# Rebuilding the tail of an encoder block, and splitting merge and output operands eight chunks sooner

**Profiler page.** One profiled execution on the slowest core, in us unless ns is written; L12 is line 12 of the kernel. 1 busy time (PEld: TensorE's weight loads), 2 busy tenths in 40 slices (PEclk: granted clock), 3 DMA queues, 4 the chain that ended last, 5 costly groups with the idle time before them and its releaser, 6 DMA issues.

```text
span 1900.4 us, 28871 instructions
## 1 busy us (share of the span) xinstructions
PE 1813.7 (95%) x12231; PEld 1163.6 (61%) x12231; DVE 902.1 (47%) x1495; ACT 535.3 (28%) x876; POOL 77.3 (4%) x52
## 2 busy tenths in 40 slices
PE   7999999999999999999899999999999999999995
PEld 7978998987777777878743444433444433444331
DVE  6865567655646776665422332323332323323234
ACT  5653343533445665444410000000000000000001
POOL 0011020020200000100000000000000000000000
PEclk9999999999999999999999999999999999999997
DMA  6533433333333447757599999999999999999994
GB/s 237 183 128 112 134 108 117 133 112 112 112 123 123 155 151 254 266 181 267 217 374 421 421 421 421 421 421 421 421 421 421 421 421 421 421 421 421 421 421 187
DMA packets 127996, 539.80 MB, mean 284 GB/s; under 512 B 15601, under 2 KB 15867, under 8 KB 78075
## 3 DMA queue, kind: packets, MB, share of 16 engines
q1 hardware_dynamic: 127595, 537.92, 72.1%
q10 hardware_dynamic: 272, 0.01, 0.0%
HBM read 535.80 MB, written 2.10 MB: 283 GB/s over the span
## 4 chain that ended last, share of the span: by engine, by line
PE 44%; DMA 4%; DVE 2%; issue 0%; SPq 0%; ACT 0%; DVEq 0%; ACTq 0%
PE banks L1026 22%; PE banks L1050 10%; PE banks L1012 6%; DMA arena<-in_w_exp_up_dram 4%; PE banks L1065 4%; DVE arena L1841 1%; PE banks L1035 1%; PE banks L998 0%; PE banks L977 0%; DVE arena L1898 0%; SPq L547 0%; DVE arena L1890 0%; DVE late L1832 0%; PE banks L981 0%; DVE arena L1732 0%
## 5 line engine op out<-in xcount | busy, mean ns | idle before, releaser
L659 PE MATMUL banks<-rounded 128*128 128x256 f32 (+1 forms) x1280 | 448.7, 351 | 9.9 <-DVE rounded L1452 6.3
L1452 DVE TENSOR_TENSOR rounded<-arena,rounded 128x512 fp32r<-128x512 f32 x480 | 335.8, 720 | 212.8 <-ACT rounded L1166 209.8
L660 PE MATMUL banks<-rounded 128*128 128x256 f32 (+1 forms) x1280 | 434.7, 340 | 0.0
L661 PE MATMUL banks<-rounded 128*128 128x256 f32 (+1 forms) x1280 | 434.2, 339 | 0.0
L1166 ACT ACTIVATE rounded<-arena 128x512 fp32r<-128x512 f32 x480 | 296.5, 630 | 387.5 <-PE banks L661 384.7
L1026 PE MATMUL banks<-arena 128*64 128x512 f32 x1400 | 369.0, 600 | 3.8 <-DMA arena<-in_w_exp_up_dram 2.9
L1841 DVE SCALAR_TENSOR_TENSOR arena<-banks,arena 128x512 f32<-128x512 f32 x256 | 192.0, 750 | 226.0 <-PE banks L1065 211.9
L659 PEld LDWEIGHTS banks<-rounded 128*128 128x128 f32 x1280 | 245.7, 192 | 46.2 <-issue 13.1
L661 PEld LDWEIGHTS banks<-rounded 128*128 128x128 f32 x1280 | 245.9, 192 | 26.7
L660 PEld LDWEIGHTS banks<-rounded 128*128 128x128 f32 x1280 | 246.3, 192 | 22.9
L1026 PEld LDWEIGHTS banks<-arena 128*64 128x64 f32 x1400 | 109.0, 137 | 184.8 <-issue 183.2
(11 more groups left out here) (262 smaller groups left out, 1175.0 us busy)
## 6 DMA issues: line engine op xcount, KB each, us to landing
arena<-in_w_exp_down_dram SPq DMA_DIRECT2D x89, 1024.0 KB, 26.4
arena<-in_w_in_dram SPq DMA_DIRECT2D x88, 1024.0 KB, 4.9
arena<-in_w_exp_up_dram SPq DMA_DIRECT2D x88, 1024.0 KB, 24.8
arena<-in_w_exp_gate_dram SPq DMA_DIRECT2D x87, 1024.0 KB, 25.9
upper<-in_w_exp_gate_dram SPq DMA_DIRECT2D x41, 1024.0 KB, 26.0
upper<-in_w_exp_up_dram SPq DMA_DIRECT2D x40, 1024.0 KB, 26.0
upper<-in_w_exp_down_dram SPq DMA_DIRECT2D x39, 1024.0 KB, 26.3
arena<-in_w_out_dram SPq DMA_DIRECT2D x16, 1024.0 KB, 5.3
```

Source lines behind the costliest of these rows:

```text
L659: mm(out, lh, rh, start=first, stop=False, skip_group_check=True)
L660: mm(out, lh, rl, start=False, stop=False, skip_group_check=True)
L661: return mm(out, ll, rh, start=False, stop=final, skip_group_check=True)
L1452: tt_(low, unit(m // 4)[:, m % 4, :], high.bitcast(F32), ALU.subtract).then_inc(split_l, 1)
```

**Starting point.**

- median of three runs: 1903.7 us (1903.11 to 1904.48)
- profiled execution: 1902.19 us, span 1900.4 us
- TensorE busy: 1813.7 us (95%), mean granted clock 0.984
- VectorE, ScalarE, GpSimd busy: 902.1, 535.3, 77.3 us
- HBM read: 535.8 MB, 283 GB/s over the span

**Computes.**

```python
def reference(...):
    h = rms_norm(x, g_mix)
    x = x + token_mixers(h, ...)
    h = rms_norm(x, g_ffn)
    x = x + hier_moe(h, ...)
    return rms_norm(x, g_final)

# end of token_mixers
    merged = (sigmoid(gate_a) * (y_a @ w_branch_a)
              + sigmoid(gate_d) * (y_d @ w_branch_d))
    return merged @ w_out

# hier_moe: each token uses 2 of 32 experts
    hid = silu(einsum("td,edf->tef", t, w_gate)) * einsum("td,edf->tef", t, w_up)
    y = einsum("tef,efd->td", hid * combine[..., None], w_down)
```

**Patch.** The rows of the last expert are scattered through eight banks in four pairs, with each pair waiting for its own half of the rows; ScalarE squares each block after its add; GpSimd multiplies the left half of x by the final gain, ScalarE scales that half by the inverse root, and VectorE does the right half. In the merge, y_a is split eight chunks ahead of M0. The first four eighths of the output operand are split before chunk O0 is used, with the feed of weight chunks cut around them; two transposes of TensorE move from chunks 4 and 6 to chunks 1 and 5 of the output product. Declarations of semaphores and of scratch, and the branch for overfull experts, are left out of this diff.

```diff
+LAST_PAIRS = [(0, 0, (7, 3)), (1, 0, (0, 1)), (0, 1, (2, 4)), (1, 1, (5, 6))]
+Y_EARLY = (len(BLOCKS) - 1, KC // 2 - 3)
...
# SyncE: stores
             for t in range(TT):
-                for u in range(2):
-                    sp.wait_ge(fin_dve, FINAL_ROWS - 3 + 2 * t + u)
+                for u, ready in enumerate((left_out, right_out)):
+                    sp.wait_ge(ready, t + 1)
...
# TensorE
                     if k == 0:
                         pe.wait_ge(m_split_l, c // 2 + 1)
-                        if c in (4, 6):
-                            turn_merged(c // 2)
+                        if c in (1, 5):
+                            turn_merged(2 + c // 5)
...
+                    if signal and jj == 0:
+                        last.then_inc(last_y, 1)
...
-            for pair in range(4):
-                scatter(NE - 1, pair)
+            pe.wait_ge(ws_ready, NE // 2)
+            pe.wait_ge(gather_read, 2 * NE)
+            pe.wait_ge(added, 8 * (NE - 1))
+            for t, jj, pair_banks in LAST_PAIRS:
+                pe.wait_ge(y_low_in, 2 * NE - 1 + jj)
+                for i, y in enumerate((rows_high, rows_low)):
+                    for g in range(2):
+                        rows = slice(64 * g, 64 * g + 64)
+                        last = mm(bank(pair_banks[g]), ws[rows, (NE - 1) % 2, t, :], y[rows, jj, :], start=(i == 0), stop=(i == 1))
+                        if i:
+                            last.then_inc(scatter_done, 1)
...
# ScalarE
+                    if (i, s) == Y_EARLY:
+                        act.wait_ge(chunk_used, M0 - KC // 2)
+                        y_high(0)
...
             act.wait_ge(chunk_used, M0)
-            y_high(0)
+            y_high(1)
             block_end(len(BLOCKS) - 1)
-            y_high(1)
-            feed(O0 + LEAD - 1)
-            act.wait_ge(chunk_used, O0)
+            feed(O0 - 1)
             for k in range(8):
-                if k == 1:
-                    feed(O0 + LEAD)
+                if k == 2:
+                    feed(O0 + 1)
+                if k == 4:
+                    feed(O0 + LEAD - 1)
+                    act.wait_ge(chunk_used, O0)
+                if k == 5:
+                    feed(O0 + LEAD + 1)
                 act.wait_ge(merged_turned, k // 2 + 1)
...
             act_(nlam, one_c, ACT.Sqrt)
-            act.wait_ge(added, 8 * NE)
+            act.wait_ge(scatter_done, 8 * (NE - 1))
+            act.wait_ge(last_y, 1)
+            act_(rows_high[:, 0, :], bank(5), ACT.Copy).then_inc(y_high_in, 1)
+            act.wait_ge(weights_used, used_by("down", NE - 1, 3))
+            act_(rows_high[:, 1, :], bank(6), ACT.Copy).then_inc(y_high_in, 1)
...
+            n = 8 * (NE - 1)
+            for t, jj, _ in LAST_PAIRS:
+                for g in range(2):
+                    n += 1
+                    act.wait_ge(added, n)
+                    k = 2 * jj + g
+                    act_(junk, x_sb[:, t, NB * k:NB * k + NB], ACT.Square, accum_out=ss_part[:, t, k:k + 1]).then_inc(squared, 1)
+                    act.wait_ge(squared, n - 8 * (NE - 1))
             act.wait_ge(fin_dve, 1)
-            act_(junk[0], x_sb[:, 0, :], ACT.Square, accum_out=fin_ss[:, 0:1]).then_inc(fin_act, 1)
-            act.wait_ge(fin_act, 1)
+            act_(fin_ss, fin_ss, ACT.Sqrt, bias=eps_c[:, 0:1], scale=1.0 / D).then_inc(fin_root, 1)
             act.wait_ge(fin_dve, 2)
-            act_(fin_ss, fin_ss, ACT.Sqrt, bias=eps_c[:, 0:1], scale=1.0 / D).then_inc(fin_act, 1)
+            for t in range(TT):
+                act.wait_ge(x_scaled_in, 2 * t + 2)
+                act_(x_sb[:, t, 0:D // 2], x_scaled[:, t, :], ACT.Copy, scale=fin_ss[:, t:t + 1]).then_inc(left_out, 1)
...
# GpSimd
+            for k in range(4):
+                t, c = k // 2, slice(NB * (k % 2), NB * (k % 2) + NB)
+                pool.wait_ge(added, 8 * (NE - 1) + k + 1)
+                tt_(x_scaled[:, t, c], x_sb[:, t, c], g_last[:, c], ALU.mult).then_inc(x_scaled_in, 1)
...
# VectorE
+                    if (i, s) == Y_EARLY:
+                        y_low(0)
...
-                    feed(n + LEAD - (n == O0))
+                    if n == O0:
+                        feed(O0 - 1)
+                        merged_low(0)
+                        merged_low(1)
+                        feed(O0 + 1)
+                        merged_low(2)
+                        merged_low(3)
+                        feed(O0 + LEAD - 1)
+                    else:
+                        feed(min(n + LEAD, O0 - 1))
                     dve.wait_ge(chunk_used, n)
...
-                    if n == O0:
-                        merged_low(0)
-                        feed(n + LEAD)
...
-            for k in range(1, 8):
+            merged_low(4)
+            feed(O0 + LEAD + 1)
+            for k in range(5, 8):
                 merged_low(k)
...
-            for pair in range(4):
-                add_scattered(NE - 1, pair, slice(NE - 1, NE))
+            for t, jj, pair_banks in LAST_PAIRS:
+                for g in range(2):
+                    dve.wait_ge(scatter_done, n + 1)
+                    y = x_sb[:, t, NB * (2 * jj + g):NB * (2 * jj + g) + NB]
+                    stt_(y, bank(pair_banks[g]), m_weight[:, t, NE - 1:NE], y, ALU.mult, ALU.add).then_inc(added, 1)
+                    n += 1
...
-            fline(V.tensor_tensor_reduce(out=junk[1], in0=x_sb[:, 1, :], in1=x_sb[:, 1, :],
-                                         scale=1.0, scalar=0.0, op0=ALU.mult, op1=ALU.add, accum_out=fin_ss[:, 1:2]))
-            dve.wait_ge(fin_act, 2)
-            fline(V.reciprocal(fin_ss, fin_ss))
+            dve.wait_ge(squared, 8)
+            V.tensor_reduce(fin_ss, ss_part, AX.X, ALU.add).then_inc(fin_dve, 1)
+            dve.wait_ge(fin_root, 1)
+            V.reciprocal(fin_ss, fin_ss).then_inc(fin_dve, 1)
+            dve.wait_ge(fin_dve, 2)
             dve.wait_ge(final_in, 16)
+            c = slice(D // 2, D)
             for t in range(TT):
-                for u in range(2):
-                    c = slice(1024 * u, 1024 * u + 1024)
-                    fline(stt_(x_sb[:, t, c], x_sb[:, t, c], fin_ss[:, t:t + 1], g_last[:, c], ALU.mult, ALU.mult))
+                stt_(x_sb[:, t, c], x_sb[:, t, c], fin_ss[:, t:t + 1], g_last[:, c], ALU.mult, ALU.mult).then_inc(right_out, 1)
```

More of the change, by code:

```diff
@@ L92 @@
 LG_COPIED, GROUP_MAX, TOP_TWO, MASK_READY, RANK_READ, ROUTE_FLAG = 5, 13, 29, 32, 35, 53
-FINAL_ROWS = 7
+LAST_PAIRS = [(0, 0, (7, 3)), (1, 0, (0, 1)), (0, 1, (2, 4)), (1, 1, (5, 6))]
 SCATTER = [(t, jj, g) for t in range(TT) for jj in range(2) for g in range(2)]
@@ L416, in encoder @@
         silu_g, hid = at(LATE + 1536, 4, SLOTS), at(LATE + 1536 + 256, 4, SLOTS)
-        junk = [at(2 * SLOT, D), at(3 * SLOT, D)]
+        junk, x_scaled = at(2 * SLOT, 512), at(3 * SLOT, TT, D // 2)
         g_last = at(SLOT_AT[len(PIECES) % NSLOT], D)
@@ L455, in encoder @@
         scatter_done, added = sem("scatter_done"), sem("added")
-        final_in, fin_act, fin_dve, stored = sem("final_in"), sem("fin_act"), sem("fin_dve"), sem("stored")
+        last_y, final_in, stored = sem("last_y"), sem("final_in"), sem("stored")
+        squared, fin_root, fin_dve, x_scaled_in = sem("squared"), sem("fin_root"), sem("fin_dve"), sem("x_scaled_in")
+        left_out, right_out = sem("left_out"), sem("right_out")
         gdn_count = StageCounts(GDN_STAGES)
@@ L605, in _ @@
             with sp.If(sp_over > 0):
-                sp.wait_ge(final_in, 16)
                 with sp.Fori(1, ROUNDS) as r:
@@ L612, in _ @@
                             sp.dma_start(again_target(s), again_source(e, s)).then_inc(full[s], 16)
-                sp.wait_ge(added, 8 * ROUNDS * NE)
-                sp.dma_start(g_last, g_final.partition_broadcast(P)).then_inc(final_in, 16)
             for t in range(TT):
-                for u in range(2):
-                    sp.wait_ge(fin_dve, FINAL_ROWS - 3 + 2 * t + u)
+                for u, ready in enumerate((left_out, right_out)):
+                    sp.wait_ge(ready, t + 1)
                     c = slice(1024 * u, 1024 * u + 1024)
@@ L1043, in down, with down_part @@
                     pe.wait_ge(full[slot_of("down", X, k)], landed("down", X, k))
-                    down_part(piece("down", X, k), k).then_inc(weights_used, 1)
-            def down_part(w, k):
+                    down_part(piece("down", X, k), k, X == NE - 1 and k == 3).then_inc(weights_used, 1)
+            def down_part(w, k, signal=False):
                 for jj in range(2):
@@ L1268, in att_stage, with y_high @@
                                   scale=diff_w))
+            def y_high(br):
+                y = (ya, yd)[br]
+                for i in range(4):
+                    act_(y_part[br][0][:, 2 * i:2 * i + 2, :], y[:, 2 * i:2 * i + 2, :], ACT.Copy).then_inc(y_split_h, 1)
             feed(LEAD)
@@ L1345, in _ @@
                     act_(ws.rearrange("p e t n -> p (e t n)"), bank(0), ACT.Copy).then_inc(ws_ready, 1)
```

(59 more changed lines are left out.)

**Predicted.** The prediction took TensorE to set the pace at the merge, the expert stream to follow, and nothing to overlap in the tail: 1903.7 - 6.3 (merge) - 7.2 (tail) = 1890.2 us, range 1886.0 to 1895.5.

**After the run.** Run time went down by 0.77%.

| | before | after |
|---|---|---|
| median of five runs each | 1903.11 us (1897.38 to 1904.48) | 1885.96 us (1883.83 to 1888.64) |
| profiled execution | 1902.19 us, span 1900.4 us | 1888.64 us, span 1886.8 us |
| TensorE busy, mean granted clock | 1813.7 us, 0.984 | 1807.2 us, 0.988 |

The ratio is 0.9923, with a 95% interval of 0.9909 to 0.9937: 14.7 us less, between 12.0 and 17.3. That is under 1%, with the ratio 1 outside the interval. The medians lie 17.2 us apart. The two traces differ by 13.6 us; that of after is the slowest of its five runs. Runs of one kernel differ by up to 7 us, and the traces show where part of that arises: the copy that ends the attention starts at 724.34 us before and at 724.00 us after, but at 719.14 us in one experiment whose code up to there is that of after (the warming root behind the branch).

A forecast was written before the change was run, and what follows sets the result against it.

The forecast's parts named there:

- 3.5 us at the start of the merge: Around the merge's start: 2.1 us of idle TensorE and up to 1.8 us of slow matmuls; most of 3.5 us returns.
- 3.2 us at the output product: Switch of operands to the output product: TensorE busy for 30.75 of 34 us; most of 3.2 us returns with earlier splits.
- the discount: Merge: only most of the 3.5 and 3.2 us was expected back, counted as 6.3 us.
- The expert stream follows whole: Experts after the output product: the stream, at 421 GB/s, begins when that product is done; a shift reaches the end nearly whole.
- some 0.9 us of root and reciprocal: Tail, after the last add and square: root and reciprocal take some 0.9 us before the first scaling, near 1885.1.
- the shared scaling: Tail: stores fill the 7.0 us to the span's end, so sharing adds little; 7.2 us in all for the tail.
- The way to slower: Early splits starve the weight feed, gaps and slow clock return, GpSimd's products slow VectorE's adds: about 1909 us; slower 0.02.

**Why the prediction was right, and where its terms were off.**

**Cause of the outcome.** The kernel became faster by 14.7 us for two reasons that do not touch each other. The early splits took away TensorE's pauses at the two switches of operands and the slow matmuls behind the first: alone they gave 1894.98 us (ratio 0.9954). Eight banks and squares per block let the final norm begin its scaling 6.5 us sooner: the new tail alone gave 1895.81 us (0.9967). With both it took 1885.96 us (0.9923). In the traces the first is worth 7.74 us and the second 5.83 us.

**Merge: right in mechanism, mis-sized.** The prediction held that splitting sooner would take back most of 3.5 us at the start of the merge and 3.2 us at the output product, and counted 6.3 us. Measured: 7.74 us. With the split of y_a alone moved back to the start of the merge, 4.0 us of it returned; the other 3.7 us are what is left for the output product, as no run moved its splits alone. The trace before shows why the first is more than its gap. These are matmuls of 128 x 512 on TensorE around that gap, start and duration in us:

```profile
734.58 0.39 PE L660 MATMUL banks<-rounded 128*128 128x512 f32 x1
734.81 0.39 PE L661 MATMUL banks<-rounded 128*128 128x512 f32 x1
737.29 0.47 PE L659 MATMUL banks<-rounded 128*128 128x512 f32 x1 [2.09 <-issue]
...
738.10 0.63 PE L659 MATMUL banks<-rounded 128*128 128x512 f32 x1
...
739.38 0.63 PE L659 MATMUL banks<-rounded 128*128 128x512 f32 x1
739.80 0.63 PE L660 MATMUL banks<-rounded 128*128 128x512 f32 x1
...
741.47 0.40 PE L661 MATMUL banks<-rounded 128*128 128x512 f32 x1
741.71 0.40 PE L659 MATMUL banks<-rounded 128*128 128x512 f32 x1
741.94 0.39 PE L660 MATMUL banks<-rounded 128*128 128x512 f32 x1
```

Starts lie 0.227 us apart at the upper level of TensorE's clock, 2.4 GHz. The gap takes 737.29 - 734.81 = 2.48 us from one start to the next, 2.25 more than usual. From 738.1 us on the starts lie 0.42 us apart, until 741.5; the granted clock there is 0.51, the lower level of 1.2 GHz. The twelve matmuls from 737.29 to 741.71 take 4.42 us instead of 2.72, another 1.7 us. Together that is 3.95 us. At the output product the same count, from start to start, gives 1.69 us at 827.6 and 1.89 us at 840.7. An idle column shows 1.53 and 1.73 there: it begins at the modelled end of a matmul, which lies behind the start of its successor when TensorE is full, so it shows 0.16 us too little for each gap. So 3.5 us should have been 4.0, and 3.2 should have been 3.6; the prediction's own readings, 2.1 us of pause and 1.8 us of slow matmuls, already gave 3.9 for the first. The rest of the miss is the discount that it took from its own sum of 6.7.

**The expert stream follows whole: right.** The prediction said that a shift ahead of the stream reaches the end nearly whole. With both halves, from the transposes to the last down product it took 1006.31 us against 1006.00 before, with transfers at 421 GB/s in both. Single traces show this to within about 1.5 us: that stretch lay between 1006.00 and 1007.55 us in all kernels measured.

**Tail: right in mechanism, mis-sized the other way.** The prediction counted 7.2 us, 7.0 of them up to the first scaling of the final norm (its terms add up to 7.25, a start at 1884.85 and not at 1885.1); measured are 5.83 us, of which 6.5 were gained up to the first scaling and 0.7 lost behind it, in the stores. The step that failed ahead of the first scaling is the end of the chain: "some 0.9 us of root and reciprocal". It took 1877.81 - 1875.71 = 2.1 us, because a table load of 1.28 us stands ahead of the root. The change itself brought that load there. In the kernel before, the warming root, which fetches the table early, stands behind the branch for overfull experts, and its load at 1876.23 us falls where ScalarE waits for the adds. The change moved the warming root ahead of that branch; the diff, which leaves the branch out, prints the line as if it had stayed. The squares behind the branch then loaded another table at 1867.97 us, and the root had to load its own again. With the warming root moved back behind the branch the load before the root disappeared and the first scaling came 1.29 us sooner. The Trainium skill, "ScalarE activation tables: per-element evaluation and per-set limits", section "Table sets in the compiler and the runtime", says that table loads are placed per block, by the greedy longest run. The trace agrees on the block, as the load ahead of the branch did not serve behind it. It does not agree on the longest run: behind the branch, squares followed by a root took two loads, and a warming root, squares and a root took one. Against this loss stands a gain: the adds started 0.67 us apart instead of 0.8 and ended 1.2 us sooner than counted, of which 0.5 us was left behind the squares, which take 0.75 us each and ended last.

**Stores: sharing added nothing.** The prediction gave the shared scaling 0.2 us. With VectorE doing all four scalings, which then end 2.4 us later, the tail took 25.80 us against 26.58 us shared. From the first store's issue to the end are 7.0 us before, 7.8 us after, and 6.9 us unshared. The bulk of the stores moves at about 400 GB/s from the first one on, so what counts is when the first store starts. Why the shared stores end 0.9 us later is not settled, and this is the larger part of the tail's miss: in four of the five traces with shared scaling a trickle of 13 to 38 GB/s follows the bulk of the stores, and in the fifth, that of the new tail alone, it is absent and the stores took 6.9 us too.

**The way to slower did not happen.** The feed held: TensorE is busy for all of the 135 us from 725 to 860 us. GpSimd's products did not slow the adds: 5.36 us with and without them. The Trainium skill, "GPSIMD Engine Reference", section "Specifications", names contention with VectorE instructions that have two inputs in SBUF; these adds take one input from PSUM, and the trace agrees, with no difference.

The two misses, 1.4 us too little at the merge and 1.4 us too much in the tail, cancelled by luck in the sum of 13.5 us against 13.6 in the traces. The median of after, 1885.96 us, lies at the very bound of the forecast range (1886.0) and 4.2 us below the likeliest value.

**What to carry to other kernels.**

When one engine paces a stage, count a pause from start to start and add the slow matmuls that the trace shows behind it: 2.25 us of pause cost 3.95 us here. Prepare the first operands of a stage while the stage before it still runs, and what is gained reaches the end if all that follows starts from it. A warming activation worked here only within its own stretch of program: with a branch between, the load came back on the chain. Where stores are bound by their transfer, start the first one sooner; making the later ones ready sooner gained nothing here.

**What the runs showed of the hardware that was not expected.**

- After a gap of 2.25 us at the start of the merge TensorE's granted clock was at its lower level (0.51) from 738.1 to 741.5 us, beginning 0.8 us after work had resumed; after gaps of 1.7 and 1.9 us at the output product it stayed at 1.00.
- The add of 128 x 512 lasts 0.74 to 0.75 us in both kernels. Where VectorE waited for its own add before, the second of a pair started 0.85 us behind the first (1.60 us a pair); where it did not, 0.67 us behind it, overlapping its end (1.41 us a pair, with the same two banks).
- The time to reach the end of the attention varied from 719.14 to 724.91 us between traces with the same work up to there; between 60 and 250 us the mean clock was 0.97 in the trace of after and 1.00 in the one that was ahead.
